# Two residual blocks on one core: a third K tile of the first modulation half on TensorE, norm rows without a diagonal, another order in the gated attention, and the final scaling on three engines

## What was changed

The first modulation half: TensorE takes K tiles 0, 1 and 7, VectorE tiles 2 to 6; the two fillers that waited for VectorE's last tiles go, and one stands behind tile 1. `row_of` multiplies the factor column, broadcast as weights, by the identity, once for each 128 tokens, so that VectorE's product with the identity goes in norms 1 to 5; a filler ahead of the column sums goes in norm 1, and one between them in norm 5. In the gated attention the half of a token panel stands ahead of the product that makes the norm's row and the other half behind it, VectorE scales the gated attention before it normalises the third unit of the block attention, and TensorE's wait for the last evacuation of ScalarE moves behind two panels. At the end ScalarE multiplies the tiles by the gain as they become ready, VectorE multiplies tiles 0 to 3 and 4 to 6 by the row, GpSimd multiplies tile 7 by a copy of the row, and three stores take them out. The diff, without the semaphores' names and one semaphore that is merged with another:

```diff
@@ -65,7 +65,8 @@
 SCORE_BANK = [0, 2, 3, 0, 2, 0]
 
 FIRST_ORDER = [0, 1, 4, 5, 8, 9, 2, 3, 6, 7, 10, 11]
-PE_MOD = 2
+PE_MOD = (0, 1, KT - 1)
+DVE_MOD = range(2, KT - 1)
 N_HALF = 6
 FF2_UNIT = [(h, kk) for h in range(2) for kk in range(8)]
 DOWN_UNIT = [(0, 0), (0, 1), (0, 2), (0, 3), (1, 0), (1, 1), 8, 9, 10, (1, 2), (1, 3), 11]
...
@@ -362,10 +363,10 @@
                     else:
                         free(rg, s)
                         sp.dma_start(raw[:, s, :], panels[(down + 3 * j) * SLOTS + N_MOD_FIRST + unit]).then_inc(landed[s], 16)
-            for q in range(4):
-                sp.wait_ge(S["fin_ok"], q + 1)
-                sp.dma_start(out[:, 2 * q:2 * q + 2, :], tmp_a[:, 2 * q:2 * q + 2, :]).then_inc(S["stored"], 16)
-            sp.wait_ge(S["stored"], 4 * 16)
+            for done, n, ks in (("fin_ok", 1, slice(0, 4)), ("fin_pool", 1, slice(7, 8)), ("fin_ok", 2, slice(4, 7))):
+                sp.wait_ge(S[done], n)
+                sp.dma_start(out[:, ks, :], tmp_a[:, ks, :]).then_inc(S["stored"], 16)
+            sp.wait_ge(S["stored"], 3 * 16)
 
         def need(eng, s, value):
 
@@ -462,6 +463,9 @@
             sum_squares(3)
 
             sum_squares(4)
+            pool.wait_ge(S["rr_ok"], 4)
+            nc.gpsimd.tensor_tensor(out=tmp_a[:, KT - 1], in0=tmp_a[:, KT - 1], in1=rr_sb[:], op=ALU.mult
+                                    ).then_inc(S["fin_pool"], 1)
 
 
         @block.scalar
...
@@ -934,13 +938,22 @@
                     last_tap(c, fconv_acc, fconv_w, fconv_b, S["ftap_act"])
                 split_hi(up + c + 1, SLOTS - 1)
 
+            def final_scaled(k):
+                nc.scalar.activation(tmp_a[:, k], xres[:, k], ACT.Copy, scale=col("final_g", k))
+
             for j in range(2):
                 for g in range(1 - j, 3 - j):
                     split_all(GROUP["down"] + 3 * j + g + 1)
                 if j == 1:
                     root_table()
-                squares(range(4 * j, 4 * j + 4), RES_DOWN)
+                for k in range(4 * j, 4 * j + 4):
+                    squares((k,), RES_DOWN)
+                    if k < KT - 1:
+                        final_scaled(k)
             root(4)
+            final_scaled(KT - 1)
+            act.wait_ge(S["rs_mm"], 6)
+            nc.scalar.copy(rr_sb[:], aux[:, 0, 0:T]).then_inc(S["rr_ok"], 1)
 
 
         @block.vector
@@ -968,9 +981,9 @@
             def mod_first_panel(n):
                 dve.wait_ge(mod_in[n // 2], 32)
                 if n < KT:
-                    mod_panel(mod_first[:, n], n, S["mod_acc_ok"], n + 1 - PE_MOD, PE_MOD)
+                    mod_panel(mod_first[:, n], n, S["mod_acc_ok"], DVE_MOD.index(n) + 1, DVE_MOD[0])
                 else:
-                    mod_panel(mod_first[:, n], n - KT, S["mod_acc_ok"], n + 1 - PE_MOD)
+                    mod_panel(mod_first[:, n], n - KT, S["mod_acc_ok"], len(DVE_MOD) + n - KT + 1)
 
             def mod_raw_panel(rg, s, k):
                 dve.wait_ge(landed[s], rg * 16 + 16)
@@ -992,13 +1005,7 @@
             def inverse(n, dst):
 
                 dve.wait_ge(S["rt_done"], n + 1)
-                step(nc.vector.reciprocal(dst, stat[:, 0]))
-
-            def broadcast(n, src, wait=True):
-
-                tt(out=diag[:], in0=spread(ident, 1, TT), in1=spread(src, 2, P), op=ALU.mult).then_inc(S["rs_done"], 1)
-                if wait:
-                    dve.wait_ge(S["rs_mm"], n)
+                return nc.vector.reciprocal(dst, stat[:, 0])
 
             rs_ps = aux[:, 3, 0:T]
 
@@ -1081,7 +1088,7 @@
                 tt(out=tmp_b[:, a], in0=tmp_b[:, a], in1=tmp_b[:, a + 1], op=ALU.add).then_inc(S["sq_sum"], 1)
             dve.wait_ge(S["rt_done"], 1)
             step(nc.vector.reciprocal(flat(diag[:]), flat(diag[:])))
-            for n in range(PE_MOD, KT):
+            for n in DVE_MOD:
                 mod_first_panel(n)
             dve.wait_ge(x_in[0], 16)
             split_lo(0, 0)
...
@@ -1293,8 +1300,8 @@
             add_unit(0, (7,), 16, halves=1)
             split_lo(GROUP["ff1"], 1)
             dve.wait_ge(S["res_ok"], RES_OUT + KT)
-            inverse(1, stat[:, 1])
-            broadcast(1, stat[:, 1])
+            inverse(1, stat[:, 1]).then_inc(S["rs_done"], 1)
+            dve.wait_ge(S["rs_mm"], 1)
             norm_apply(1, lambda k: modc[:, 32 + k:33 + k], lambda k: modc[:, 24 + k:25 + k],
                        lambda k: split_lo(GROUP["ff1"], {3: 2, 7: 3}[k]) if k in (3, 7) else None)
 
@@ -1357,14 +1364,12 @@
             split_lo(i2, 3)
             dve.wait_ge(S["res_ok"], RES_FF2 + KT)
 
-            inverse(2, stat[:, 2])
+            step(inverse(2, stat[:, 2]))
             step(tt(out=stat[:, 3], in0=stat[:, 2], in1=aux[:, 2, TT:2 * TT], op=ALU.mult))
             tt(out=stat[:, 3], in0=stat[:, 3], in1=stat[:, 2], op=ALU.mult).then_inc(S["ratio_ok"], 1)
-            inverse(3, stat[:, 1])
-            step(tt(out=stat[:, 1], in0=stat[:, 1], in1=stat[:, 2], op=ALU.mult))
-            broadcast(2, stat[:, 1], wait=False)
+            step(inverse(3, stat[:, 1]))
+            tt(out=stat[:, 1], in0=stat[:, 1], in1=stat[:, 2], op=ALU.mult).then_inc(S["rs_done"], 2)
             dve.wait_ge(S["rr_ok"], 1)
-            broadcast(3, stat[:, 2], wait=False)
 
             def glr_scaled():
                 dve.wait_ge(S["glr_mm"], 1)
@@ -1515,12 +1520,12 @@
             tt(out=og2[:].rearrange("p h (t i) -> p (h t) i", t=TT), in0=spread(ident, 1, GLA_HEADS * TT),
                in1=spread(og_stat[:, 1], 2, P), op=ALU.mult).then_inc(S["og_diag"], 1)
             moba_max(2)
-            moba_normalise(2)
             dve.wait_ge(S["og_row"], 1)
             step(tt(out=og[:], in0=og[:], in1=proj_ps[:, 0].rearrange("p (n t) -> p n t", n=GLA_HEADS), op=ALU.mult))
             for h in range(GLA_HEADS):
                 last = stt(out=og[:, h], in0=og[:, h], scalar=col("gla_g", h), in1=gr_sb[:, h], op0=ALU.mult, op1=ALU.mult)
             last.then_inc(S["gla_f"], 1)
+            moba_normalise(2)
             split_lo(o2, 2)
             dve.wait_ge(S["gla_f"], 1)
             dve.wait_ge(S["gla_h"], 1)
@@ -1559,8 +1564,7 @@
             lo3((6, 7))
             split_lo(up, 3)
             dve.wait_ge(S["res_ok"], RES_OUT2 + KT)
-            inverse(4, stat[:, 1])
-            broadcast(4, stat[:, 1], wait=False)
+            inverse(4, stat[:, 1]).then_inc(S["rs_done"], 1)
             dve.wait_ge(S["rr_ok"], 3)
             norm_apply(3, lambda k: col("ffn_g", k), lambda k: zero8[:, k:k + 1],
                        lambda k: split_lo(up + 1, k // 2) if k % 2 else None, rs=rr_sb[:])
@@ -1623,12 +1627,10 @@
             add_unit(0, (7,))
             dve.wait_ge(S["res_ok"], RES_DOWN + KT)
 
-            inverse(5, stat[:, 1])
-            broadcast(5, stat[:, 1])
-            for k in range(KT):
-                last = stt(out=tmp_a[:, k], in0=xres[:, k], scalar=col("final_g", k), in1=rs_ps, op0=ALU.mult, op1=ALU.mult)
-                if k % 2:
-                    last.then_inc(S["fin_ok"], 1)
+            inverse(5, stat[:, 1]).then_inc(S["rs_done"], 1)
+            dve.wait_ge(S["rs_mm"], 5)
+            for ks in (slice(0, 4), slice(4, 7)):
+                tt(out=tmp_a[:, ks], in0=tmp_a[:, ks], in1=spread(rs_ps, 1, ks.stop - ks.start), op=ALU.mult).then_inc(S["fin_ok"], 1)
 
 
         @block.tensor
...
@@ -1738,7 +1740,8 @@
                         mm(dst, xh, wh, start=first and k == 0, stop=False)
                         mm(dst, xh, wl, start=False, stop=False)
                         ins = mm(dst, xl, wh, start=False, stop=last and k == 1)
-                ins.then_inc(used, 1)
+                if TT - 1 in tiles:
+                    ins.then_inc(used, 1)
 
             def mean_square(n, ks, weighted=False):
 
@@ -1755,10 +1758,13 @@
                 if KT - 1 in ks:
                     ins.then_inc(S["ms_mm"], 1)
 
-            def row_of(n):
+            def row_of(n, src=1, bank=3):
 
                 pe.wait_ge(S["rs_done"], n)
-                mm(aux[:, 3, 0:T], ones[:], flat(diag[:]), start=True, stop=True).then_inc(S["rs_mm"], 1)
+                for t in range(TT):
+                    ins = mm(aux[:, bank, t * P:t * P + P], spread(stat[:, src, t], 1, P), ident, start=t == 0, stop=True,
+                             skip_group_check=True)
+                ins.then_inc(S["rs_mm"], 1)
 
             def mod_sum(cols_ps, first=True, nts=range(8)):
 
@@ -1784,16 +1790,15 @@
                 ins = mm(aux[:, 2, 0:T], avg_d[:], tmp_b[:, k], start=k == 0, stop=k == 6)
             ins.then_inc(S["ms_mm"], 1)
             pe.wait_ge(S["c_ready"], 1)
-            pe.wait_ge(mod_in[0], 32)
-            for k in range(PE_MOD):
+            for k in PE_MOD:
+                pe.wait_ge(mod_in[k // 2], 32)
                 for nt, dst in enumerate(first_cols(0)):
                     mm(dst, mod_first[:, k, nt * P:nt * P + P], silu_c[:, k:k + 1], start=k == 0 and nt == 0, stop=False, skip_group_check=True)
```

(35 more changed lines are left out.)

## The computation

```python
c_act = silu(c)
mod = (c_act @ w_mod + b_mod)            # [1024] @ [1024, 6144]
sh1, sc1, g1, sh2, sc2, g2 = split(mod, 6)
h = rms_norm(x) * (1 + sc1) + sh1        # needs sh1 and sc1: the first 2048 columns of w_mod
...
x = x + g1 * (mixed @ w_out)
h2 = rms_norm(x) * (1 + sc2) + sh2       # "norm 1" below
x = x + g2 * (square(relu(h2 @ w_ff1)) @ w_ff2)
x = rms_norm(x, final_norm_w)            # "norms 2 and 3"
...
og = og * rsqrt(mean(og * og, -1) + EPS) * gla_norm_g
y_gla = merge_heads(og) * silu(gr)
x = x + concat([y_moba, y_gla], -1) @ w_out_2
...                                      # rms_norm_2 with ffn_norm_g, "norm 4"
return rms_norm_2(x, final_norm_g_2)     # "norm 5", the output
```

## Where the time went without the edit

| what | value |
|---|---|
| median of 3 runs | 933.76 us (932.61 to 934.38) |
| the profiled execution | 932.68 us, span of the profile 931.0 us |
| TensorE matmuls (PE) | busy 918.6 us, 99% of the span |
| VectorE (DVE) / ScalarE (ACT) / GpSimd (POOL) | busy 709.8 / 561.6 / 93.7 us |
| chain that ended last | PE 92%, DVE 4%, DMA 2%, issue 1%, ACT 1% |
| granted TensorE clock | mean 0.996 of full speed |
| DMA | 175.53 MB, mean 189 GB/s; 354 and 362 GB/s in the first two of 40 slices |

### Profiler output for the unedited kernel

One profiled execution on the slowest core, in us unless ns is written; L12 is line 12 of the kernel. 1 busy time (PEld: TensorE's weight loads), 2 busy tenths in 40 slices (PEclk: granted clock), 3 DMA queues, 4 the chain that ended last, 5 costly groups with the idle time before them and its releaser, 6 DMA issues.

```text
span 931.0 us, 17427 instructions
## 1 busy us (share of the span) xinstructions
PE 918.6 (99%) x6700; PEld 845.6 (91%) x6700; DVE 709.8 (76%) x964; ACT 561.6 (60%) x818; POOL 93.7 (10%) x81
## 2 busy tenths in 40 slices
PE   8999999999999999999999999999999999999997
PEld 5799999999899989989888888999878999999885
DVE  5957888889889968558777556679886798877654
ACT  4376655687877765446555345566665676666442
POOL 0000200023423300010000001303100100000000
PEclk9999999999999999999999999999999999999999
DMA  9954465577677756555666656536423365655661
GB/s 354 362 172 154 164 196 185 179 236 247 214 237 249 242 181 205 182 158 161 201 187 193 186 183 197 161 105 193 134 93 115 114 200 186 202 182 182 197 207 47
DMA packets 85708, 175.53 MB, mean 189 GB/s; under 512 B 5440, under 2 KB 46800, under 8 KB 85648
## 3 DMA queue, kind: packets, MB, share of 16 engines
q1 hardware_dynamic: 84528, 172.12, 56.9%
q10 hardware_dynamic: 752, 1.27, 0.5%
q0 software_dynamic: 368, 1.31, 0.4%
HBM read 173.63 MB, written 1.05 MB: 188 GB/s over the span
## 4 chain that ended last, share of the span: by engine, by line
PE 92%; DVE 4%; DMA 2%; issue 1%; ACT 1%; SPq 0%; DVEq 0%; ACTq 0%
PE proj_ps L1649 17%; PE proj_ps L1666 17%; PE proj_ps L1650 17%; PE proj_ps L1651 17%; PE proj_ps L1669 9%; DVE mod_acc L965 2%; PE proj_ps L1738 1%; PE proj_ps L1739 1%; PE proj_ps L1740 1%; PE aux L1766 1%; DMA mod_first<-in_panels 1%; PE aux L2070 1%; PE aux L2097 1%; PE aux L1753 1%; DMA raw<-in_panels 1%
## 5 line engine op out<-in xcount | busy, mean ns | idle before, releaser
L953 DVE TENSOR_TENSOR w_lo<-raw,w_hi 128x1024 fp32r<-128x1024 f32 x276 | 342.8, 1255 | 124.4 <-ACT w_hi L473 123.9
L473 ACT CAST w_hi<-raw 128x1024 fp32r<-128x1024 f32 x276 | 286.1, 1047 | 173.7 <-PE proj_ps L1651 69.8
L1649 PE MATMUL proj_ps<-act_pair,w_hi 128*128 128x256 f32 x1016 | 290.0, 285 | 0.0
L1651 PE MATMUL proj_ps<-act_pair,w_lo 128*128 128x256 f32 x1016 | 287.3, 283 | 0.0
L1650 PE MATMUL proj_ps<-act_pair,w_hi 128*128 128x256 f32 x1016 | 287.3, 283 | 0.0
L1649 PEld LDWEIGHTS proj_ps<-act_pair,w_hi 128*128 128x128 f32 x1016 | 194.6, 192 | 3.7 <-issue 1.7
L1650 PEld LDWEIGHTS proj_ps<-act_pair,w_hi 128*128 128x128 f32 x1016 | 194.8, 192 | 0.6
L1651 PEld LDWEIGHTS proj_ps<-act_pair,w_lo 128*128 128x128 f32 x1016 | 194.7, 192 | 0.0
L1666 PE MATMUL proj_ps<-ff_pair,w_hi 128*128 128x512 f32 x256 | 69.9, 394 | 0.0
L1666 PE MATMUL proj_ps<-act_pair,w_hi 128*128 128x512 f32 x248 | 67.7, 394 | 0.0
L437 POOL TENSOR_TENSOR tmp_b<-tmp_b 128x512 f32<-128x512 f32 x4 | 5.2, 1296 | 462.0 <-ACT tmp_b L496 462.0
(11 more groups left out here) (351 smaller groups left out, 1632.8 us busy)
## 6 DMA issues: line engine op xcount, KB each, us to landing
raw<-in_panels SPq DMA_DIRECT2D x308, 512.0 KB, 4.1
mod_first<-in_panels SPq DMA_DIRECT2D x16, 512.0 KB, 10.1
xres<-in_x_t SPq DMA_DIRECT2D x2, 512.0 KB, 5.6
out_t<-tmp_a SPq DMA_DIRECT2D x4, 256.0 KB, 2.2
wst<-in_ws_t POOLq DMA_DIRECT2D x1, 512.0 KB, 3.8
bs_sb<-in_bs_rows POOLq DMA_DIRECT2D x1, 512.0 KB, 4.5
level_sb<-in_levels ACTq DMA_DIRECT2D x1, 512.0 KB, 5.2
cols<-in_cols ACTq DMA_DIRECT2D x1, 267.0 KB, 5.3
```

Of the source, the lines that this page charges most:

```text
L473: nc.scalar.copy(w_hi[:, s, :], raw[:, s, :]).then_inc(hi_done, 1)
L953: tt(out=w_lo[:, s, :], in0=raw[:, s, :], in1=w_hi[:, s, :].bitcast(F32), op=ALU.subtract).then_inc(taken, 1)
L1649: mm(dst, hi, xh, start=first and k == 0 and nt % 2 == 0, stop=False, skip_group_check=True)
L1651: ins = mm(dst, lo, xh, start=False, stop=last and k == ks - 1, skip_group_check=True)
```

## Forecast, written ahead of the run

The prediction took TensorE to bound the kernel (92% of the chain that ended last); gains of 0.7 us at the start, 0.8 at norm 1 and 0.6 at the end took 933.8 to 931.7 us, range 930.4 to 933.2.

## On the chip

The edit hardly moved the run time (-0.46%).

The kernel after takes 929.61 us (median of 6 runs, 928.75 to 930.61) against 933.82 us before (6 runs beside it, 931.22 to 934.38): a ratio of 0.9954, 95% interval 0.9937 to 0.9971, so 2.7 to 5.9 us less. The two profiled executions took 930.61 and 932.68 us. That is 2.07 us apart, since the profiled run of after is the slowest of its six, and that of before is faster than four of the six runs beside it. The traces can therefore show where about 2 us went; the rest has to be looked for in what changes from one execution to the next.

A forecast was written before the change was run, and what follows sets the result against it.

The forecast's parts named there:

- Norm 1, 0.8 us: Norm 1: column sums end 0.5 us earlier without the filler, 0.42 us identity product goes, second filler may cost 0.1 to 0.2.
- Gated attention, zero: Gated attention: the new order changes no work of TensorE, which shows no wait there now, so gain zero.
- Start, 0.7 us: First modulation half: VectorE ends 1.3 us earlier, TensorE finishes tile 7 near 19.7 us and becomes the later; gain 0.7 us.
- a way to a slower time: Lost TensorE cushion before the gated attention's row, and clock drop at the start without two fillers: some 4 us; slower 0.06.
- End, 0.6 us: Kernel end: identity product gone, 0.3 us; two long products replace eight scalings, longer last store, 0.4 us stays; gain 0.6 us.
- Norms 2 to 4, nothing: Norms 2 to 4: they run beside TensorE's panels, so their change gives nothing.
- The sum, 2.1 us: Whole kernel: gains at the start, norm 1 and the end total 2.1 us, taking 933.8 to 931.7 us.

## Looking back

### Why the prediction was right and wrong

The forecast was 931.7 us (930.4 to 933.2), 2.1 us less; measured were 929.61 us, a ratio of 0.9954 (0.9937 to 0.9971). The side was right, the gain was twice as large, and the measured time lies outside the range. **The main cause of the measured gain is the shorter serial chain at norm 1 together with the gated attention's order: with these and the rows of norms 2 to 4 alone the kernel took 930.07 us, 0.9972 of before (0.9961 to 0.9983), while the start alone (1.0007) and the end alone (1.0012) gave no gain that can be measured.** Of these 2.9 us the traces place 1.4 us, 0.8 at norm 1 and 0.6 in the gated attention; where the rest comes from is not shown.

- *Norm 1, 0.8 us: right.* TensorE's first matmul behind it comes 0.8 us earlier, by the filler ahead of the column sums and the product with the identity, as forecast. With norm 1 alone changed the kernel took 931.05 us, 0.9981 of before (0.9968 to 0.9994).
- *Gated attention, zero, "it shows no wait there now": this step failed.* There was a wait of 0.51 us ahead of the first panel of the output projection, which stood in the list of TensorE's waits of the kernel before, put down to "issue"; it ended with ScalarE's copy of the value projection, whose wait the change moves behind two panels. The stage is 0.6 us shorter in the trace. Besides, the old order sometimes loses the clock: in two of five traces with it TensorE ran at 1.2 GHz for 3.4 us from 688.9 us on or a little later, 1.6 us lost, and in none of four with the new order. That is too few traces to show that the order is the reason. With this order and norms 2 to 4 alone the kernel took 931.33 us, 0.9989 (0.9975 to 1.0003).
- *Start, 0.7 us: this step failed.* VectorE's time, the landing of tile 7 and the moment TensorE had it (19.7 us forecast, 19.76 measured) were right. What was left out of the sum is the clock, which the forecast named only as a way to a slower time: the sum over partitions began 0.8 us earlier and took 2.78 us in place of 2.00. In the traced run with the start alone changed the clock fell a little later and 0.6 us were kept, hardly more than the 0.5 us by which the unchanged start differs between traces. The median of 12 such runs was 932.94 us, 1.0007 of before (0.9986 to 1.0027): no gain that can be measured.
- *End, 0.6 us: right in the traces and not beyond them.* It measured 0.75 us, and the terms came much as forecast: two long products of 2.09 us in place of eight scalings of 3.22, and 0.8 us given back by longer stores. (The forecast's own terms, 0.3 us for the row and 0.4 us for scalings and stores, add to 0.7.) With the end alone changed the kernel took 933.49 us, 1.0012 (0.9996 to 1.0028); in its trace most of the gain was lost again, as the clock fell just ahead of the two row products (1.92 us in place of 1.05).
- *Norms 2 to 4, nothing: right.* TensorE's offset is 0.8 us ahead of norms 2 and 3 and behind them, and 1.4 us ahead of norm 4 and behind it.
- *The sum, 2.1 us, from one execution taken for all of them: as far as the runs show, this is what put the time outside the range.* The two traces are 2.1 us apart as well, but that is luck: the 0.7 us of the start that didn't come stand against 0.6 us of the gated attention that weren't in the sum. And neither trace stands for its kernel: the profiled run of before lay 1.1 us under the median of its group and that of after 1.0 us over its own. Later groups of before, 35 and 29 runs, had medians of 932.96 and 932.90 us; against those the kernel after is 3.3 us faster, not 4.2 (a rough figure, across groups). The lowest times, 931.14 before and 928.75 after, are 2.4 us apart. The remaining 1 to 2 us fit losses that some executions have and others don't. Some are losses of the clock. One is not, and the change doesn't touch it: at full clock, TensorE waits 1.0 to 1.2 us for VectorE in the state space scan, in six of nine traces, those of before and after among them. Long runs became rarer: 17 of 64 runs of before took 934 us and more, and 1 of 30 runs of the kernels that have both the new norm 1 and the new order.

What stays open: whether norm 1 with its old fillers ever lost the clock. With norm 1 alone changed none of 12 runs reached 934 us, but no trace shows such a loss. The three moves in the gated attention (the halves of the panel, VectorE's order, the wait) were not measured apart; the traces show the wait of 0.5 us and when it ended, and no more. How often executions that were not traced have the wait in the scan is not known; a median could move by 1 us with it. Nor is it shown why the whole change did better than its parts add up to; six runs and intervals of 3 us can hide 1 us.

### What to carry to other kernels

Where a kernel is bound by one engine, read every wait of that engine in its list, the half-microsecond one with no good name too, and look for which other engine ended something just before it ended: moving one wait behind work that doesn't need it was worth nearly as much in the traces as a rebuilt end (0.6 and 0.75 us). Before giving TensorE a serial chain of one-column matmuls in place of another engine's work, look at the granted clock around it: here it fell while the profile showed TensorE busy for 2.00 of 2.00 us. Dense matmuls straight behind such a chain are no sure guard: in one trace the clock fell 0.6 us into a weight panel behind one-column sums.

When a change is worth 2 us in 930, one trace of each kernel is a sample of one: look at the spread of the untraced runs before giving a narrow range. And compare traces stage by stage also where nothing was changed: the wait of 1 us in the scan shows only there.

### What the hardware showed

The length of the slow stretch at the start varies between executions of the same start: with that of before it was 3.4 us in four traces, 10.2 us in one, and two had none. The Trainium skill, "TensorE: Matmul & The Clock Gate", section "What's actually happening", says that the gate has two levels and that one and the same kernel has a different number of slow matmuls at its start from run to run. The rows here agree: stretches wholly inside a slow time read 0.50, all others 1.00 or a mix. Here the slow time is not that of the first matmuls, as the clock of before reads 1.00 until 22 us.

Where the slow stretch lies decides what it costs. While TensorE waits for VectorE it costs nothing that can be seen: the two traces without one begin the second half's scaling 0.1 us later and 0.4 us earlier than that of before, the four with 3.4 us between 0.5 us earlier and at the same time. In the sum over partitions it cost 0.8 us. In the traced run of 936.77 us, with the start of before, 10.2 us of it cost some 3 us.

A factor column broadcast as weights against the identity makes the row in about the same time as ones against a diagonal: four matmuls in 0.61 us (norm 1 after) against two in 0.70 us (before), and VectorE's 0.42 us for the diagonal are saved.
